# The first gate tile of the merge made during attention step 7 of a two-block transformer kernel on one Trainium2 core

## The chip, the cores and the metric

The kernel runs on one core of a Trainium2 chip. The metric is the device time of one execution in microseconds. Three runs of the kernel before took 2182.49, 2183.70 and 2183.99 us; their median is 2183.7 us.

## What is computed

The reference is two blocks in a row on a sequence of 512 tokens, 1024 features, in float32. The part that the change touches is the token mixer of the second block, which makes four branches of 256 features (pooling, Fourier, Hyena long convolution, neighbourhood attention) and merges them under sigmoid gates:

```
def token_mixer(proj, k_ctx, v_ctx, p, on_grid):
    y_pool = pool_mixer(cols(POOL_OFF, MIX_WIDTH), p['pool_w'], p['pool_scale'])
    y_fnet = fourier_mixer(cols(FNET_OFF, MIX_WIDTH))
    y_hyena = hyena_mixer(cols(HYENA_OFF, 3 * MIX_WIDTH), p)
    y_na = neighbourhood_attention(q, k, v, k_ctx, v_ctx, p['na_rpb'])
    gates = jax.nn.sigmoid(cols(GATE_OFF, N_BRANCH_2 * D_MODEL))
    merged = 0
    for b, y in enumerate((y_pool, y_fnet, y_hyena, y_na)):
        merged = merged + gates[..., b * D_MODEL:(b + 1) * D_MODEL] * (y @ p['w_branch'][b])
    return merged @ p['w_out']
```

The gate columns of the projection depend only on the normalised input of the block, not on the four branches.

## The kernel before

Activations lie transposed: features in 128 partitions, the 512 tokens along the row. A float32 product is made of three TensorE matmuls on operands split in a high and a low part (fp32r): high by high, high by low, low by high.

**The weight stream.** All weights come in 395 chunks of 128x1024 float32 (512 KB), in the order that `stream_plan` writes down. A chunk goes through four slots: SyncE's queue loads it to `raw`, ScalarE copies it to `whi` (L221, `split_high`), GpSimd makes `wlo` = raw - whi (L226, `split_low`), and TensorE uses both. Chunk c has slot c % 4. Its load waits for the `wlo` of chunk c-4, its `whi` for TensorE's last use of chunk c-4. The calls of `split_high` say only how many chunks are split at a place, not which; which ones follows from the plan. TensorE takes the chunks in the plan's order (`begin`).

**A tile.** `tile_unit` (L248 to L250) makes one output tile of 128x512 from one chunk: 8 k-tiles with 3 matmuls each, 24 matmuls into one PSUM bank. It waits for the chunk's `wlo` and until the bank's last content was taken.

**The attention steps.** `mixers_pe`, `mixers_act` and `mixers_dve` write out eight steps (n = 0 to 7: two head pairs by four query tiles) by hand, each engine in its own order. In step n, TensorE issues the scores of step n+1 (L1947), the output of step n-1 (L1983), the context scores of step n+1 (L1958), and then the transposes of step n's probabilities (L1968), which wait for VectorE to divide them (L2057). ScalarE does exp (L1993, L1994) and copies the transposes out of PSUM (L2006). The second Hyena order runs in steps 4 to 7: its products on VectorE (L1878 to L1888), and in step 7 TensorE's two back transforms (`hyena_back_pe`, L1910 to L1912), one before and one after the transposes. The seventh step is n = 6. Attention uses banks 4 to 7, and the Hyena back transforms banks 2 and 3; banks 0 and 1 held Hyena's spectrum, which VectorE has taken in step 5.

**The merge.** `merge_pe` has for each of 8 output tiles u: gate tiles 0, 1 and 2 into banks 0, 1 and 2, then the four branch products (L2167 to L2169, 24 matmuls, one chunk), then gate tile 3. The branch products wait for `ylo` number 7. `merge_act` first makes the eight `yhi` (L2185), which wait for Hyena's last output (L1931) and attention's, then splits a chunk before each sigmoid (L2193); each sigmoid also waits for `ylo` number 7. `merge_dve` makes the eight `ylo` (L2210), then gates and adds (L2220, L2224).

Of the kernel before, what the change touches and what calls it, by code (L numbers as in the profile page):

```python
# [23 lines left out]
MIX = 256  # L24
GATES2 = 4
# [96 lines left out]
def program(nc, t):  # L122
# [1698 lines left out]
    def hyena_turn_pe(q, o):  # L1821
        for m in range(2):
            q.wait_ge(*hy_dve.at(f"pq{o}", 1))
            q.wait_ge(*emptied(2 + m))
            fill(2 + m, "z turned", o, m)
            for i in range(2):
                for t in range(2):
                    ins = q.e.transpose(bank[2 + m][:, t * MIX + i * P:t * MIX + (i + 1) * P], hpq[:, i, m * 256 + t * P:m * 256 + (t + 1) * P], ident)
            ins.then_inc(*hy_pe.up("turned", o, m))
# [131 lines left out]
    def na_turn_pe(q, s):  # L1961
        p = pr[STEPS.index(s) % 2]
        for b, blocks in ((0, [(0, k) for k in range(TT)]), (1, [(1, k) for k in range(TT)]), (2, [(hh, TT + k) for hh in range(2) for k in range(MT)])):
            q.wait_ge(*na_dve.at("p", *s, 1 if b else 0))
            q.wait_ge(*emptied(TURNED[b]))
            fill(TURNED[b], "na turned", *s, b)
            for n, (hh, k) in enumerate(blocks):
                i = q.e.transpose(bank[TURNED[b]][:, n * P:(n + 1) * P], p[hh][:, k * P:(k + 1) * P], ident)  # L1968
            i.then_inc(*na_pe.up("turned", *s, b))
# [91 lines left out]
    def mixers_pe(q):  # L2061
        na_scores_pe(q, STEPS[0])
        na_ctx_pe(q, STEPS[0])
        fnet_pe(q)
        hyena_turn_pe(q, 0)
        for n, s in enumerate(STEPS):
            o = n // 4
            if n + 1 < len(STEPS):
                na_scores_pe(q, STEPS[n + 1])
            if n:  # L2070
                na_out_pe(q, STEPS[n - 1])
            if n + 1 < len(STEPS):
                na_ctx_pe(q, STEPS[n + 1])
            if n in (3, 7):
                hyena_back_pe(q, o, 0)
            elif n == 4:
                hyena_turn_pe(q, 1)
            na_turn_pe(q, s)
            if n in (0, 4):
                hyena_forward_pe(q, o)  # L2080
            elif n in (3, 7):
                hyena_back_pe(q, o, 1)
        na_out_pe(q, STEPS[-1])
# [70 lines left out]
    def merge_pe(q):  # L2154
        e = q.e
        for u in range(KT):
            for b in range(GATES2 - 1):
                tile_unit(q, ("gates", u, b), b, hhi, hlo)
            wh, wl = begin("branch", u)
            q.wait_ge(*lo_made.at("branch", u))  # L2160
            for b in range(GATES2):
                q.wait_ge(*mg_dve.at("ylo", 7))
                q.wait_ge(*emptied(4 + b))
                fill(4 + b, "branch", u, b)
                for k in range(2):
                    w = slice((2 * b + k) * P, (2 * b + k + 1) * P)
                    e.matmul(bank[4 + b][:], wh[:, w], yhi2[:, 2 * b + k, :], start=(k == 0), stop=False)  # L2167
                    e.matmul(bank[4 + b][:], wh[:, w], ylo2[:, 2 * b + k, :], start=False, stop=False)
                    i = e.matmul(bank[4 + b][:], wl[:, w], yhi2[:, 2 * b + k, :], start=False, stop=(k == 1))  # L2169
            i.then_inc(*used.up("branch", u))  # L2170
            tile_unit(q, ("gates", u, GATES2 - 1), GATES2 - 1, hhi, hlo)
        group_unit(q, [("w_out_2", i) for i in range(4)], mghi, mglo, lambda k: mg_dve.at("lo", k))
        for i in range(KT):
            if i >= 4:
                tile_unit(q, ("w_out_2", i), slot_bank("w_out_2", i), mghi, mglo)
        norm_ffn.total(q)
# [305 lines left out]
def stream_plan():  # L2482

    plan = []
    full = list(range(KT))

    def tile(name, mat, first):
        plan.append((name, mat, full, first, P))

    def rows(name, mat, first, width, k_tiles=KT):  # L2490
        nk = CHUNK // width
        for n in range(k_tiles // nk):
            plan.append((name + (n,), mat, list(range(n * nk, (n + 1) * nk)), first, width))

    sbq, sbk, sbv, mq, mk, mv, mo = (i * D for i in range(7))
    xq = 7 * D + 2 * ML_HEADS
    gate = xq + D
    for i in range(8):
        tile(("sbq", i), "w_in", sbq + i * P)
    for i in range(8):  # L2500
        tile(("sbk", i), "w_in", sbk + i * P)
        if i % 2 == 0:
            rows(("mod", i // 2), "w_mod", i // 2 * 256, 256)
    for half in range(2):
        rows(("sbv", half), "w_in", sbv + half * 512, 512)
    for h in range(SB_HEADS):
        tile(("gate0", h), "w_in", gate + h * P)
        tile(("mo", h), "w_in", mo + h * P)
        rows(("mod", 4 + h), "w_mod", (4 + h) * 256, 256)
    for u in range(KT):  # L2510
        tile(("sb_proj", u), "w_sb_proj", u * P)
    tile(("wif",), "w_if", 0)
    for i in range(8):
        tile(("mq", i), "w_in", mq + i * P)
    for i in range(8):
        tile(("mk", i), "w_in", mk + i * P)
    for half in range(2):
        rows(("mv", half), "w_in", mv + half * 512, 512)
    for h in range(ML_HEADS):
        tile(("gate1", 2 * h), "w_in", gate + D + 2 * h * P)  # L2520
        rows(("mod", 12 + h), "w_mod", (12 + h) * 256, 256)
        tile(("gate1", 2 * h + 1), "w_in", gate + D + (2 * h + 1) * P)
    for u in range(KT):
        tile(("ml_proj", u), "w_ml_proj", u * P)
    for h in range(X_HEADS):
        for k in range(2):
            tile(("xq", 2 * h + k), "w_in", xq + (2 * h + k) * P)
            if k == 0:
                rows(("mod", 16 + h), "w_mod", (16 + h) * 256, 256)
    for i in range(8):  # L2530
        tile(("memk", i), "w_mem_kv", i * P)
    for half in range(2):
        rows(("memv", half), "w_mem_kv", D + half * 512, 512)
    for h in range(X_HEADS):
        tile(("gate2", 2 * h), "w_in", gate + 2 * D + 2 * h * P)
        rows(("mod", 20 + h), "w_mod", (20 + h) * 256, 256)
        tile(("gate2", 2 * h + 1), "w_in", gate + 2 * D + (2 * h + 1) * P)
    for u in range(KT):
        tile(("x_proj", u), "w_x_proj", u * P)
    for i in range(KT):  # L2540
        tile(("w_out", i), "w_out", i * P)
    k_at = MIX * 6
    for half in range(2):
        for u in range(HALF):
            tile(("ff1", HALF * half + u), "w_ff1", (HALF * half + u) * P)
        for g in range(2):
            for n in range(HALF // 2):
                k = half * HALF + 2 * n
                plan.append((("ff2", half, g, n), "w_ff2", [k, k + 1], g * 512, 512))
    for b in range(2):  # L2550
        tile(("ctxk", b), "w_in_2", k_at + b * P)
    rows(("ctxv",), "w_in_2", k_at + MIX, MIX)

    for i in range(14):
        tile(("proj", i), "w_in_2", i * P)
    plan.append((("spec_sin",), "spec_sin", "blocks", 0, P))
    plan.append((("spec_cos",), "spec_cos", "blocks", 0, P))
    rows(("nv",), "w_in_2", k_at + MIX, MIX)
    plan.append((("fnet", 0), "fcos", [0, 1], 0, 512))
    plan.append((("fnet", 1), "fsin", [0, 1], 0, 512))  # L2560
    for o in range(2):
        for part in ("sum", "dif"):
            plan.append((("hy", o, part), "hy_" + part, "blocks", 0, P))
        for part in ("even", "odd"):
            plan.append((("hy", o, part), "hy_" + part, list(range(TT)), 0, MIX))
    for u in range(KT):
        for b in range(GATES2 - 1):
            tile(("gates", u, b), "w_in_2", 8 * MIX + b * D + u * P)
        tile(("branch", u), "w_branch", u * P)
        tile(("gates", u, GATES2 - 1), "w_in_2", 8 * MIX + (GATES2 - 1) * D + u * P)  # L2570
    for i in range(KT):
        tile(("w_out_2", i), "w_out_2", i * P)
    for i in range(FFN_TILES):
        tile(("ffn gate", i), "w_up", FFN + i * P)
        tile(("ffn up", i), "w_up", i * P)
    for g in range(2):
        for n in range(FFN_TILES // 2):
            plan.append((("down", g, n), "w_down", [2 * n, 2 * n + 1], g * 512, 512))
    return plan
# [117 lines left out]
```

## Time and profile before

| what | value |
|---|---|
| median of 3 runs | 2183.7 us |
| the profiled execution's own time | 2179.24 us |
| its span | 2177.5 us |
| TensorE (PE) busy | 2110.5 us, 97% of the span |
| ScalarE busy | 858.1 us |
| GpSimd busy | 851.2 us |
| VectorE busy | 788.3 us |
| mean granted TensorE clock | 0.985 of full speed |
| share of TensorE in the chain that ended last | 91% |

The busy time of an engine is the time with at least one instruction on it; matmuls are pipelined, so that a row's duration is longer than the distance to the next matmul. The granted clock of TensorE has two levels here, 0.5 (1.2 GHz) and 1.0 (2.4 GHz). Times in the rows are from the start of the span.

### The profile page before, as it was taken

Reading aid. Unit: us, or ns where it says so; the run is one execution under the profiler, and the core shown is the slowest. Engines: PE = TensorE matmul, PEld = TensorE weight load, DVE = VectorE, ACT = ScalarE, POOL = GpSimd, SP = SyncE. Lnnn points to the kernel's source line nnn. Section 1 sums busy time; section 2 is a strip of 40 time slices with the busy share of each in tenths; the row PEclk is TensorE's granted clock in tenths of the full one; section 3 lists DMA queues with packets and bytes.
Section 4 is the critical chain, followed back from the end, with each engine's and each line's share of the span. In section 5 each row is a group of like instructions: output and inputs, shape, how many; then the busy total and the mean of one; then the engine's idle time right before and its main releaser. Section 6 shows DMA issues by size and latency. Waiting matters only on the chain.

```text
span 2177.5 us, 23868 instructions
## 1 busy us (share of the span) xinstructions
PE 2110.5 (97%) x9990; PEld 1711.3 (79%) x9990; DVE 788.3 (36%) x1119; ACT 858.1 (39%) x1282; POOL 851.2 (39%) x351
## 2 busy tenths in 40 slices
PE   6999999999999999999999999988999999999997
PEld 5777778887778877878888886766888877888886
DVE  3002221942543324632022037677322236533202
ACT  4226664644624435443134233345422233333221
POOL 3342234541233624444444443421444442544441
PEclk9999999999999999999999999988999999999999
DMA  4332332221324433322222232321222221222221
GB/s 152 144 126 78 117 113 100 102 92 59 115 97 153 157 116 126 128 95 97 97 97 97 97 128 78 115 78 40 97 97 97 97 89 67 107 97 97 97 97 48
DMA packets 60545, 222.16 MB, mean 102 GB/s; under 512 B 6836, under 2 KB 7348, under 8 KB 60054
## 3 DMA queue, kind: packets, MB, share of 16 engines
q1 hardware_dynamic: 60438, 220.64, 27.7%
q8 instruction: 79, 1.29, 0.2%
q14 instruction: 28, 0.23, 0.0%
HBM read 218.51 MB, written 2.10 MB: 101 GB/s over the span
## 4 chain that ended last, share of the span: by engine, by line
PE 91%; DVE 6%; ACT 2%; issue 1%; POOL 1%; DMA 0%; DVEq 0%; ACTq 0%
PE bank L248 17%; PE bank L250 17%; PE bank L249 17%; PE bank L1329 4%; PE bank L1328 4%; PE bank L1327 4%; PE bank L273 2%; PE bank L274 2%; PE bank L275 2%; PE bank L291 2%; PE bank L293 2%; PE bank L292 2%; PE bank L423 1%; PE bank L572 1%; PE bank L581 1%; PE bank L806 1%
## 5 line engine op out<-in xcount | busy, mean ns | idle before, releaser
L226 POOL TENSOR_TENSOR wlo<-raw,whi 128x1024 fp32r<-128x1024 f32 x347 | 851.0, 2458 | 1292.2 <-ACT whi L221 1291.9
L248 PE MATMUL bank<-hhi,whi 128*128 128x512 f32 x1432 | 564.7, 394 | 4.2 <-DVE gu L2314 2.0
L249 PE MATMUL bank<-hlo,whi 128*128 128x512 f32 x1432 | 558.0, 390 | 0.0
L250 PE MATMUL bank<-hhi,wlo 128*128 128x512 f32 x1432 | 558.0, 390 | 0.0
L221 ACT ACTIVATE whi<-raw 128x1024 fp32r<-128x1024 f32 x347 | 364.6, 1053 | 406.3 <-PE bank L1329 198.5
L248 PEld LDWEIGHTS bank<-hhi,whi 128*128 128x128 f32 x1432 | 269.4, 188 | 67.4 <-issue 10.3
L249 PEld LDWEIGHTS bank<-hlo,whi 128*128 128x128 f32 x1432 | 269.5, 188 | 56.5 <-issue 1.5
L250 PEld LDWEIGHTS bank<-hhi,wlo 128*128 128x128 f32 x1432 | 269.2, 188 | 56.8
L1327 PE MATMUL bank<-ff_uhi,whi 128*128 128x512 f32 x256 | 99.6, 389 | 0.0
L1328 PE MATMUL bank<-ff_ulo,whi 128*128 128x512 f32 x256 | 99.6, 389 | 0.0
L1329 PE MATMUL bank<-ff_uhi,wlo 128*128 128x512 f32 x256 | 99.6, 389 | 0.0
L1327 PE MATMUL bank<-ffn_hi,whi 128*128 128x512 f32 x176 | 68.5, 389 | 0.0
L1328 PE MATMUL bank<-ffn_lo,whi 128*128 128x512 f32 x176 | 68.5, 389 | 0.0
L1329 PE MATMUL bank<-ffn_hi,wlo 128*128 128x512 f32 x176 | 68.5, 389 | 0.0
L1400 DVE TENSOR_TENSOR resid<-bank,resid 128x512 f32<-128x512 f32 x16 | 11.0, 689 | 155.7 <-PE bank L1329 155.6
L273 PE MATMUL bank<-hhi,whi 128*128 128x512 f32 x128 | 53.3, 416 | 10.6 <-DVE hlo L384 3.8
L2235 DVE SCALAR_TENSOR_TENSOR resid<-bank,mod,resid 128x512 f32<-128x512 f32 x16 | 12.0, 749 | 135.2 <-PE bank L1329 109.3
L291 PE MATMUL bank<-whi,hhi 128*128 128x512 f32 (+1 forms) x160 | 59.4, 371 | 0.8 <-ACT sb_kv L540 0.8
L2193 ACT ACTIVATE gate<-bank 128x512 f32<-128x512 f32 x32 | 19.1, 598 | 102.8 <-PE bank L250 102.7
L293 PE MATMUL bank<-wlo,hhi 128*128 128x512 f32 (+1 forms) x160 | 58.9, 368 | 0.0
L292 PE MATMUL bank<-whi,hlo 128*128 128x512 f32 (+1 forms) x160 | 58.9, 368 | 0.0
L2220 DVE TENSOR_TENSOR mg<-bank,gate 128x512 f32<-128x512 f32 x8 | 5.5, 692 | 139.3 <-PE bank L2169 139.3
(501 smaller groups left out, 3342.6 us busy)
## 6 DMA issues: line engine op xcount, KB each, us to landing
raw<-in_stream_dram SPq DMA_DIRECT2D x395, 512.0 KB, 3.6
x<-in_xT_dram SPq DMA_DIRECT2D x4, 512.0 KB, 5.2
resid<-in_xT_dram SPq DMA_DIRECT2D x1, 2048.0 KB, 7.3
out_dram<-result SPq DMA_DIRECT2D x4, 512.0 KB, 2.7
na_bias<-in_rpb_dram SPq DMA_DIRECT2D x2, 896.0 KB, 5.5
x_mem<-in_memT_dram SPq DMA_DIRECT2D x1, 1024.0 KB, 4.8
ctx<-in_ctxT_dram SPq DMA_DIRECT2D x1, 1024.0 KB, 7.5
consts<-in_consts_dram SPq DMA_DIRECT2D x1, 640.0 KB, 10.0
```

The costliest lines, as they stand in the source:

```text
L221: q.e.activation(whi[c % SLOTS][:], raw[c % SLOTS][:], ACT.Copy).then_inc(*hi_made.up(*NAMES[c]))
L226: q.e.tensor_tensor(wlo[c % SLOTS][:], raw[c % SLOTS][:], whi[c % SLOTS][:].bitcast(F32), ALU.subtract).then_inc(*lo_made.up(*NAMES[c]))
L248: e.matmul(out, wh[:, w], hi[:, k, 0:cols], start=(k == 0), stop=False)
L249: e.matmul(out, wh[:, w], lo[:, k, 0:cols], start=False, stop=False)
L250: i = e.matmul(out, wl[:, w], hi[:, k, 0:cols], start=False, stop=(k == KT - 1))
L273: e.matmul(out, wh[:, w], hi[:, k, 0:cols], start=(k == 0), stop=False)
L291: e.matmul(out, hi[:, k, tok], wh[:, w], start=(k == 0), stop=False)
L292: e.matmul(out, lo[:, k, tok], wh[:, w], start=False, stop=False)
L293: i = e.matmul(out, hi[:, k, tok], wl[:, w], start=False, stop=(k == KT - 1))
L1327: e.matmul(bank[b][:], wh[:, w], hi[:, k, :], start=(k == 0), stop=False)
L1328: e.matmul(bank[b][:], wh[:, w], lo[:, k, :], start=False, stop=False)
L1329: i = e.matmul(bank[b][:], wl[:, w], hi[:, k, :], start=False, stop=(k == nk - 1))
```

## The change

The gate tile u = 0, b = 0 is made in step n = 6, between the context scores of step 7 and the transposes of step 6, into bank 0. The merge's first round then makes only gate tiles 1 and 2 ahead of the branch products. The chunk moves in the plan to the place between `("hy", 1, "dif")` and `("hy", 1, "even")`, so the two chunks behind it move down by one.

```
             elif n == 4:
                 hyena_turn_pe(q, 1)
+            elif n == 6:
+                tile_unit(q, ("gates", 0, 0), 0, hhi, hlo)
             na_turn_pe(q, s)
...
         for u in range(KT):
-            for b in range(GATES2 - 1):
+            for b in range(1 if u == 0 else 0, GATES2 - 1):
                 tile_unit(q, ("gates", u, b), b, hhi, hlo)
...
         for part in ("sum", "dif"):
             plan.append((("hy", o, part), "hy_" + part, "blocks", 0, P))
+        if o:
+            tile(("gates", 0, 0), "w_in_2", 8 * MIX)
         for part in ("even", "odd"):
...
     for u in range(KT):
-        for b in range(GATES2 - 1):
+        for b in range(1 if u == 0 else 0, GATES2 - 1):
             tile(("gates", u, b), "w_in_2", 8 * MIX + b * D + u * P)
```

TensorE in step n = 6, before (`na_pt` are the transposed probabilities, `kctx` the context keys, `na_p` the probabilities):

```order
L1983 MATMUL bank<-na_pt_228,vctx 64x128 x4
L1958 MATMUL bank<-kctx,proj 128x256 x2
L1968 MATMUL bank<-consts,na_p_222 128x128 x4
L1968 MATMUL bank<-consts,na_p_223 128x128 x4
L1968 MATMUL bank<-consts,na_p_222 128x128 x2
```

and with the change, where these three rows stand eight times in a row before the transposes:

```order
L1983 MATMUL bank<-na_pt_228,vctx 64x128 x4
L1958 MATMUL bank<-kctx,proj 128x256 x2
L248 MATMUL bank<-hhi,whi_56 128x512
L249 MATMUL bank<-hlo,whi_56 128x512
L250 MATMUL bank<-hhi,wlo_60 128x512
```

The tile's 24 matmuls stand ahead of the transposes of step 6, and use slot 3 (`whi_56`, `wlo_60`). The back transforms of step 7 read slots 0 and 1 with the change, 3 and 0 before.

TensorE at the start of the merge, with the tile of the merge that follows the last attention output, before:

```order
L1983 MATMUL bank<-na_pt_227,na_v 64x128
L1983 MATMUL bank<-na_pt_228,vctx 64x128 x4
L248 MATMUL bank<-hhi,whi_54 128x512
L249 MATMUL bank<-hlo,whi_54 128x512
L250 MATMUL bank<-hhi,wlo_58 128x512
```

and with the change:

```order
L1983 MATMUL bank<-na_pt_227,na_v 64x128
L1983 MATMUL bank<-na_pt_228,vctx 64x128 x4
L248 MATMUL bank<-hhi,whi_55 128x512
L249 MATMUL bank<-hlo,whi_55 128x512
L250 MATMUL bank<-hhi,wlo_59 128x512
```

The merge's first tile is now gate tile 1 (slot 2); the two tiles 1 and 2, the branch products and all that follows stand as before. The instructions of VectorE, ScalarE, GpSimd and SyncE keep their order and their slots; only the chunk's content differs for three of them.

## Rows read from the trace of the kernel before

**Rows 1.** The page's first part: busy time, share of the span, instructions.
```profile
PE 2110.5 (97%) x9990; PEld 1711.3 (79%) x9990; DVE 788.3 (36%) x1119; ACT 858.1 (39%) x1282; POOL 851.2 (39%) x351
```

**Rows 2.** Busy time by stretch, all engines; PEclk is the granted clock.
```profile
core 0: us, PE busy (x) PEld busy (x) DVE busy (x) ACT busy (x) POOL busy (x), PEclk, DMA share, GB/s
1500.00:1510.00 10.00, 7.14 (x46) 4.24 (x46) 9.75 (x14) 6.72 (x16) 4.68 (x2) 0.92 0.29 107
1510.00:1520.00 10.00, 7.79 (x51) 7.03 (x52) 9.51 (x22) 5.42 (x14) 0.00 (x0) 0.57 0.00 1
1530.00:1540.00 10.00, 10.00 (x46) 8.29 (x45) 7.90 (x8) 5.95 (x10) 3.67 (x2) 1.00 0.28 106
```

**Rows 3.** Timeline of PE, steps 6 and 7: start, duration, what, [idle before <-releaser].
```profile
1507.87 2.07 PE L1958 MATMUL bank<-kctx,proj 64*128 64x256 f32 x4 [2.74 <-ACT na_p L1994]
1511.52 2.82 PE L1968 MATMUL bank<-consts,na_p 128*128 128x128 f32 x12 [1.59 <-DVE na_p L2057]
1515.03 1.97 PE L1983 MATMUL bank<-na_pt,na_v 128*64 128x128 f32 x16 [0.69 <-ACT na_pt L2006]
...
1521.12 1.47 PE L1968 MATMUL bank<-consts,na_p 128*128 128x128 f32 x12
...
1522.35 0.36 PE L1910 MATMUL bank<-whi,hy_yh 128*128 128x256 f32 x1
...
1525.40 1.09 PE L1983 MATMUL bank<-na_pt,na_v 128*64 128x128 f32 x16
```

**Rows 4.** Timeline of PE: 24 matmuls apart in a tile; neighbours at the low clock.
```profile
1527.66 0.40 PE L248 MATMUL bank<-hhi,whi 128*128 128x512 f32 x1
...
1533.11 0.39 PE L248 MATMUL bank<-hhi,whi 128*128 128x512 f32 x1
...
1445.29 0.41 PE L1863 MATMUL bank<-hy_zh,whi 128*128 128x256 f32 x1
1445.50 0.41 PE L1864 MATMUL bank<-hy_zl,whi 128*128 128x256 f32 x1
```

**Rows 5.** PE by stretches of 1 us: busy, granted clock, DMA.
```profile
1440.00:1441.00 1.00, 0.00 (x0) 0.54 0.49 180
...
1446.00:1447.00 1.00, 1.00 (x7) 0.55 0.00 0
...
1463.00:1464.00 1.00, 0.94 (x4) 0.98 0.54 98
...
1470.00:1471.00 1.00, 1.00 (x5) 0.60 0.00 0
...
1508.00:1509.00 1.00, 0.94 (x3) 0.67 0.27 111
...
1518.00:1519.00 1.00, 1.00 (x7) 0.71 0.00 0
```

**Rows 6.** Timeline of steps 6 and 7 on ACT and DVE.
```profile
1514.88 0.71 ACT L1993 ACTIVATE na_p<-na_p,small 128x512 f32<-128x512 f32 x1
...
1517.09 0.20 ACT L1994 ACTIVATION_READ_ACCUMULATOR na_p<-bank,small 128x1 f32 x1
...
1521.76 1.57 ACT L2006 ACTIVATE na_pt<-bank 128x512 f32<-128x512 f32 x3 [2.54 <-PE bank L1968]
...
1518.35 0.15 DVE L2051 TENSOR_TENSOR small<-small 128x2 f32<-128x2 f32 x1
1518.54 0.17 DVE L2053 RECIPROCAL small<-small 128x2 f32<-128x2 f32 x1
1518.74 1.15 DVE L2057 TENSOR_SCALAR na_p<-na_p,small 128x768 f32<-128x768 f32 x2
1519.81 1.29 DVE L1888 TENSOR_TENSOR hy_yl<-hy_y,hy_yh 128x512 fp32r<-128x512 f32 x2
```

**Rows 7.** Start of the merge: critical chain, DVE, ACT and POOL timelines, and line 2210.
```profile
1526.93 0.43 PE bank L248
...
1529.37 8.53 DVE L2210 TENSOR_TENSOR ylo<-proj,yhi 128x512 fp32r<-128x512 f32 x8 [0.70 <-ACT yhi L2185]
...
1537.98 1.28 ACT L2193 ACT_TABLE_LOAD   x1 [4.04 <-DVE ylo L2210]
...
1534.01 2.73 POOL L226 TENSOR_TENSOR wlo<-raw,whi 128x1024 fp32r<-128x1024 f32 x1 [3.08 <-ACT whi L221]
1540.90 7.12 POOL L226 TENSOR_TENSOR wlo<-raw,whi 128x1024 fp32r<-128x1024 f32 x3 [4.15 <-ACT whi L221]
...
L2210 DVE TENSOR_TENSOR ylo<-proj,yhi x8: 678/678/2877, 1529.4 to 1537.2; 128x512 fp32r<-128x512 f32 x8
```

More of the change, by code:

```diff
@@ L2077, in mixers_pe @@
                 hyena_turn_pe(q, 1)
+            elif n == 6:
+                tile_unit(q, ("gates", 0, 0), 0, hhi, hlo)
             na_turn_pe(q, s)
@@ L2156, in merge_pe @@
         for u in range(KT):
-            for b in range(GATES2 - 1):
+            for b in range(1 if u == 0 else 0, GATES2 - 1):
                 tile_unit(q, ("gates", u, b), b, hhi, hlo)
@@ L2563, in stream_plan @@
             plan.append((("hy", o, part), "hy_" + part, "blocks", 0, P))
+        if o:
+            tile(("gates", 0, 0), "w_in_2", 8 * MIX)
         for part in ("even", "odd"):
@@ L2566, in stream_plan @@
     for u in range(KT):
-        for b in range(GATES2 - 1):
+        for b in range(1 if u == 0 else 0, GATES2 - 1):
             tile(("gates", u, b), "w_in_2", 8 * MIX + b * D + u * P)
```

## The prediction

> **What bounds the kernel now.** I read the page's first part, then the busy time by stretch around the change, then TensorE's timeline there, the granted clock in steps of 1 us, the timelines of the other engines, and last the start of the merge. TensorE is busy 97% of the span [rows 1], so a tile that moves from one place to another is worth only what TensorE wastes at the new place. The stretch view shows such waste: between 1500 and 1520 us TensorE works 7.14 and 7.79 us of 10, and its clock is 0.57 on average in the second half, while VectorE is busy 9.75 and 9.51 us; behind 1530 TensorE is full at full clock [rows 2]. So steps 6 and 7 are bound by the round trip TensorE, ScalarE, VectorE, and the merge by TensorE. In the timeline the new place stands between L1958, which ends at 1509.94 (1507.87 + 2.07), and the transposes L1968, which start at 1511.52 after 1.59 us of waiting for the probabilities [rows 3].
>
> **What the merge loses.** A tile is 24 matmuls; 24 starts lie 5.45 us apart (1527.66 to 1533.11) [rows 4], 0.227 us each. This is what the merge gets shorter by, at full clock, if nothing else comes up there. The last attention output hands over to the first gate tile at 1526.93 [rows 7]. I call that T.
>
> **What step 6 gains.** The tile has all it needs at 1509.94: its `whi` and `wlo` are the ones split in step 4 by the same instructions that split the next chunk before, and bank 0 was last read by VectorE's products, which end before. It is not free. The clock is at 1.2 GHz when it starts: the 1 us rows show the fall at 1508.34 (0.67 of that microsecond's clock is a third of it at full and two thirds at half) and the return at 1518.58; in the two earlier cases the low level lasted from 1440.1 to 1446.9 and from 1463.96 to 1470.8, 6.8 us both times [rows 5]. At the low level two neighbouring 256-column matmuls start 0.21 us apart [rows 4], so I estimate 0.43 us for 512 columns, double the columns.
> - I take the low level to last 6.8 us, until 1515.15, as in the two cases in which TensorE had steady work once it resumed, since the tile closes the hole that stands in the third. From 1509.94 that is 5.2 us, 12.2 matmuls at 0.427; the other 11.8 at 0.227 take 2.7 us. The tile ends at 1517.8.
> - Then the transposes of step 6, which were ready long before. From the start of step 7's transposes at full clock to the last copy takes 2.21 us (1521.12 to 1521.76 + 1.57) [rows 3, 6]. With it: copies done at E + 2.2, E being the tile's end.
> - The output of step 6, 24 matmuls, takes 1.54 us at full clock, read from step 7 (1525.40 to T). The first back transform takes 3.05 (1522.35 to 1525.40, the second one's row), the transposes of step 7 1.23 (1521.12 to 1522.35), the second back transform 3.05, the output of step 7 1.54 [rows 3, 7]. With 0.05 for a handover, T comes 2.21 + 0.05 + 1.54 + 3.05 + 1.23 + 3.05 + 1.54 = 12.67 us after E, at 1530.5.
> - T moves by 1530.5 - 1526.9 = 3.6 us. So the tile of 5.45 us is put in for 3.6 us.
>
> **What waits behind it.** ScalarE's exp of step 7 stands behind the copies of step 6, so it starts at E + 2.2 and, at 2.4 us (1514.88 to 1517.29), ends at E + 4.6; VectorE then needs 0.4 for sum and reciprocal and 1.15 for the division, E + 6.2, and 1.2 for the last `hy_yl`, E + 7.5 [rows 6]. TensorE asks for them at E + 6.85 (transposes) and E + 8.1 (back transform). Both are in time, by 0.6 us, so I cost them at nothing. If that cover were gone, each microsecond counts in full. GpSimd and SyncE's queue pass nothing new here: the chunks' splits and loads keep their places, three of them carry other weights, and each slot is free no later than before.
>
> **What the merge's start loses in cover.** Before, three tiles (16.4 us) covered the chain Hyena output, `yhi`, `ylo`; with the change two do. The chain ends at T + 11.05 (ScalarE is let go at 1537.98); two tiles take 10.9 plus 0.2 for the first matmul's longer start, T + 11.1 [rows 4, 7]. So the wait ahead of the branch products is from 0 to 0.2 us; I take 0.1. Next: gate tile 3's `wlo` is the first of GpSimd's three from 1540.90 at 2.37 each, ready at T + 16.3, wanted at T + 16.55 [rows 7]. Its margin is 0.2 us, and the later chunks have 3 us and more. No cost.
>
> **The sum.** -5.45 + 3.57 + 0.1 = -1.8 us. Against the profiled execution (2179.24) that makes 2177.4. The median of the runs is 2183.7, 4.5 above that execution; the difference is carried over whole: 2181.9. Bounds: if the tile ran at full clock from its first matmul, E is 1515.4 and the change gives 4.2 us; if the low level lasted through the whole tile (24 x 0.427 = 10.25), E is 1520.2 and it costs 0.6. More than the whole tile, 5.45, cannot be gained, since nothing else is removed.
>
> **A rule against the trace.** The 1 us rows show the clock returning 4.9 us and 3.6 us after TensorE resumed (at 1442.0 and 1467.2), and only 10 us after it resumed at 1507.87, where a hole of 1.6 us follows at once [rows 3, 5]. The Trainium skill, page "TensorE: Matmul & The Clock Gate", section "What's actually happening", says that throttled is the default state and that activity releases it. By that rule the unbroken tile brings the clock back earlier than I take it; this is the first rival.
>
> **The rivals.**
> 1. *The clock returns early.* As after 1467.2, 3.6 us after TensorE resumed, at 1511.5: 3.7 matmuls at 0.427 and 20.3 at 0.227 end the tile at 1516.1, T at 1528.8, 1.9 later than before. Then -5.45 + 1.9 + 0.1 = -3.5: 2180.2. For it speaks that nothing interrupts the work; against it that L1958 itself, four small matmuls over 2.07 us, is thin work.
> 2. *The cover is too thin, and the result is slower.* The place is the wait of the branch products for `ylo` 7. Seven of the eight `ylo` would take some 0.68, but the longest took 2.88 [rows 7], beside GpSimd's `wlo` at 1534.01. If one more were held up like this, the branch products wait 2.2 us. A hole of 1.8 us stood ahead of the fall of the clock at 1463.96; with a wait from that length on TensorE may work 6.8 us at half speed, which costs 3.4. Sum: -1.8 + 2.2 + 3.4 = +3.8: 2187.5. Without the clock's fall, +0.4. It decides from 1.8 us of waiting; against it speaks that GpSimd's work there stands at the same distance from T as before. The Trainium skill, page "SBUF — State Buffer", section "SBUF: two separate sides", calls the port pair that VectorE and GpSimd share an exclusive lock, held for the whole instruction; the 2.88 us agrees.
> 3. *Nothing comes of it.* The clock stays low as long as before (to 1518.6, 10.2 us): 20.2 matmuls at 0.427 and 3.8 at 0.227, E = 1519.4, T 5.1 later than before, sum -0.2: 2183.5. The change then only moves the wait: what TensorE saves on the hole it pays for in slow matmuls. The third case in the rows speaks for it.
>
> **How the numbers follow.** Forecast 0.45, early clock 0.30, nothing 0.13, slower by thin cover 0.07, and 0.05 for a tile freer than my best bound of 4.2 us, by a clock that did not fall at all. The range reaches from the whole tile free (2183.7 - 5.45 = 2178.2) to the clock low through the whole tile together with one held-up `ylo` (0.6 + 2.2 - 0.1 = +2.7, 2186.4). A measurement of this kernel can tell about 0.2%, 4.4 us, from no change. Forecast, early clock and nothing lie within it; so does rival 2 by itself, with little room. Faster is the last case with what scatter adds, 0.07; slower is rival 2 with a second stall beside it, 0.06; the rest, 0.87, is no change that can be told.
>
> **What would show it.** In the changed profile: the tile starts at about 1509.9 with its first matmuls 0.43 apart, and ends near 1517.8 (1516.1 in rival 1, 1519.4 in rival 3); the 1.59 us wait ahead of L1968 is gone, and its 12 transposes take 1.5 instead of 2.8; T is near 1530.5; the branch products start 11.0 to 11.3 behind T. A tile that starts later than 1510, a new wait of over 0.5 us for `na_p` or `hy_yl` in step 7, or a wait for `ylo` of over 0.5 would make the reasoning wrong, as would a change of time in the merge's later rounds.

## The result and the profile after

Over 20 runs the changed kernel takes 2178.05 us (median; 2174.49 to 2181.09), the kernel before, over 20 runs with the three of above among them, 2180.77 us (2176.74 to 2183.99). The ratio is 0.9987, 95% interval 0.9982 to 0.9993, so the change makes the kernel faster by 2.8 us (1.5 to 3.9). The forecast was -1.8 us, within the interval; the time forecast, 2181.9, and the lower end of the range, 2178.2, lie above the measured median, since the three runs that I started from lie high in a spread of 7 us (the other 17 alone have a median of 2180.27).

The profiled execution has a span of 2173.4 us, 4.1 less than before. That is not the change alone. L1958 of step 6 starts at 1505.47, 2.4 us earlier than in [rows 3], with nothing changed ahead of it. And from the first branch product to the end it takes 635.8 us against 634.2 before, where a second profile of the same changed kernel (x8 below) takes 633.5. The merge itself, from its first to its last matmul of `yhi` by `whi`, takes 195.3 us against 195.2 before, so the later differences are not the change's either. So I measure the change from the start of L1958 to the first branch product: 35.44 us before (1507.87 to 1543.31), 32.18 after. The timeline of TensorE after, with start and duration in us in the first two columns; it answers to [rows 3, 7]:

```profile
1505.47 1.92 PE L1958 MATMUL bank<-kctx,proj 64*128 64x256 f32 x4 [2.73 <-ACT na_p L1994]
1507.32 0.79 PE L248 MATMUL bank<-hhi,whi 128*128 128x512 f32 x1
1507.91 0.63 PE L249 MATMUL bank<-hlo,whi 128*128 128x512 f32 x1
1508.34 0.63 PE L250 MATMUL bank<-hhi,wlo 128*128 128x512 f32 x1
1508.76 0.63 PE L248 MATMUL bank<-hhi,whi 128*128 128x512 f32 x1
...
1510.37 0.39 PE L250 MATMUL bank<-hhi,wlo 128*128 128x512 f32 x1
1510.60 0.39 PE L248 MATMUL bank<-hhi,whi 128*128 128x512 f32 x1
...
1514.03 1.47 PE L1968 MATMUL bank<-consts,na_p 128*128 128x128 f32 x12
1516.30 1.09 PE L1983 MATMUL bank<-na_pt,na_v 128*64 128x128 f32 x16 [0.79 <-ACT na_pt L2006]
...
1525.01 1.09 PE L1983 MATMUL bank<-na_pt,na_v 128*64 128x128 f32 x16
...
1537.65 0.47 PE L2169 MATMUL bank<-yhi,whi 128*128 128x512 f32 x1
```

The tile starts at once behind L1958, first 0.43 us apart, then 0.23. The 1.59 us wait ahead of L1968 is gone and the transposes take 1.47 instead of 2.82 us. Step 7 has no wait for `na_p` or `hy_yl`. The last attention output starts 19.54 us after L1958 instead of 17.53, so the tile costs 2.01 us here; the first branch product comes 12.64 us after it instead of 17.91, 5.27 us of the tile's 5.45.

The granted clock (the number behind the busy time, as in [rows 5]) and a ten-us stretch to set beside [rows 2] (its columns are PE, PEld, DVE, ACT, POOL, clock, DMA share, GB/s):

```profile
1506.00:1507.00 1.00, 0.94 (x3) 0.66 0.09 37
1507.00:1508.00 1.00, 1.00 (x3) 0.50 0.00 0
1508.00:1509.00 1.00, 1.00 (x4) 0.50 0.00 0
1509.00:1510.00 1.00, 1.00 (x4) 0.64 0.00 0
1510.00:1511.00 1.00, 1.00 (x6) 1.00 0.00 0
```

```profile
1510.00:1520.00 10.00, 9.21 (x73) 8.00 (x72) 7.04 (x15) 5.09 (x14) 0.00 (x0) 1.00 0.01 2
```

The low level lasts from 1506.3 to 1509.7, 3.4 us, where it was 10.2. The stretch 1510 to 1520 can't be set against the one of [rows 2] as it stands, since the step lies 2.4 us earlier here. The same part of the kernel before is 1512.4 to 1522.4: there TensorE is busy 9.31 us at a clock of 0.69 on average, VectorE 8.27 us; with the change TensorE is busy 9.21 us at 1.00 and VectorE 7.04 us. So behind the hole it is the clock that differs, not TensorE's busy time. At the merge ScalarE's first sigmoid waits for `ylo` until 1537.54, and TensorE starts the branch products at 1537.65:

```profile
1528.98 8.53 DVE L2212 TENSOR_TENSOR ylo<-proj,yhi 128x512 fp32r<-128x512 f32 x8 [0.70 <-ACT yhi L2187]
1537.54 0.60 ACT L2195 ACTIVATE gate<-bank 128x512 f32<-128x512 f32 x1 [2.69 <-DVE ylo L2212]
```

### The profile page after: what moved, and what is told of

It is laid out like the page before. It is cut to its first block, busy times and chain, and to the rows that moved or that the text cites. A ratio compares the mean times of both kernels' runs of the same rounds, so it can differ in the third digit from the quotient of the medians.

```text
span 2173.4 us, 23868 instructions
## 1 busy us (share of the span) xinstructions
PE 2109.0 (97%) x9990; PEld 1710.4 (79%) x9990; DVE 788.7 (36%) x1119; ACT 857.9 (39%) x1282; POOL 851.5 (39%) x351
## 4 chain that ended last, share of the span: by engine, by line
PE 91%; DVE 5%; ACT 2%; POOL 1%; issue 1%; DMA 0%; DVEq 0%; SPq 0%; ACTq 0%
PE bank L248 17%; PE bank L249 17%; PE bank L250 17%; PE bank L1328 4%; PE bank L1327 4%; PE bank L1329 4%; PE bank L273 2%; PE bank L274 2%; PE bank L275 2%; PE bank L291 2%; PE bank L293 2%; PE bank L292 2%; PE bank L423 1%; PE bank L572 1%; PE bank L338 1%; PE bank L581 1%
## 5 line engine op out<-in xcount | busy, mean ns | idle before, releaser
L248 PE MATMUL bank<-hhi,whi 128*128 128x512 f32 x1432 | 565.2, 395 | 4.2 <-DVE gu L2316 2.0
L248 PEld LDWEIGHTS bank<-hhi,whi 128*128 128x128 f32 x1432 | 269.6, 188 | 68.1 <-issue 10.5
L1327 PEld LDWEIGHTS bank<-ff_uhi,whi 128*128 128x128 f32 x256 | 48.1, 188 | 10.0
```

What stands on the lines that cost most here:

```text
L248: e.matmul(out, wh[:, w], hi[:, k, 0:cols], start=(k == 0), stop=False)
L1327: e.matmul(bank[b][:], wh[:, w], hi[:, k, :], start=(k == 0), stop=False)
```

## The experiments

All ran against the kernel before. Their intervals are near 2 us either way, so the profiles decide most of them. This table is worked out from the timelines: from the start of the L1958 group of step 6 to the start of the last attention output, from there to the first branch product, their sum, the difference of the sum from before, and the length of the low clock that falls in behind L1958's start (from the granted clock). The difference holds for this stretch of the program alone; the measured ratio is of the whole.

| kernel | to last output | to branch | sum | to before | low clock | measured ratio (interval) |
|---|---|---|---|---|---|---|
| before | 17.53 | 17.91 | 35.44 | | 10.2 | |
| the change | 19.54 | 12.64 | 32.18 | -3.3 | 3.4 | 0.9987 (0.9982 to 0.9993) |
| x8, the change again | 21.02 | 12.64 | 33.66 | -1.8 | 6.8 | 0.9987 (0.9978 to 0.9995) |
| x1, tile added | 19.51 | 17.91 | 37.42 | +2.0 | 3.4 | 1.0015 (1.0006 to 1.0023) |
| x2, merge short | 17.65 | 13.15 | 30.80 | -4.6 | 10.2 | 0.9982 (0.9973 to 0.9991) |
| x3, one step later | 23.01 | 12.64 | 35.65 | +0.2 | 10.2 | 1.0000 (0.9991 to 1.0008) |
| x4, behind the transposes | 21.09 | 12.64 | 33.73 | -1.7 | 6.8 | 0.9987 (0.9979 to 0.9996) |
| x5, two tiles | 26.64 | 13.99 | 40.63 | +5.2 | 6.8 | 1.0018 (1.0008 to 1.0027) |
| x9, two tiles, early split | 26.54 | 11.13 | 37.67 | +2.2 | 6.8 | 1.0013 (1.0004 to 1.0022) |
| x6, cut at k-tile 4 | 20.25 | 12.64 | 32.89 | -2.6 | 6.8 | 0.9983 (0.9974 to 0.9991) |
| x10, cut at k-tile 2 | 20.22 | 12.64 | 32.86 | -2.6 | 6.8 | 0.9982 (0.9973 to 0.9991) |
| x7, six matmuls added | 17.19 | 17.92 | 35.11 | -0.3 | 3.4 | 1.0002 (0.9993 to 1.0010) |

**The tile added, nothing taken.** On the kernel before:

```
+            elif n == 6:
+                extra_pe(q, 24)
             na_turn_pe(q, s)
```

where `extra_pe` writes 24 matmuls of 512 columns into bank 0 from the chunk of the first back transform.

> The kernel before, with 24 more matmuls of the gate tile's shape in step n = 6 (into bank 0, from the weights of the first back transform, never read) and nothing taken from the merge. My theory (the tile costs at this place only what the hole and the slow clock leave of it): the time from L1958's start to the last attention output grows by 2.0 us as in the changed kernel's profile, so the whole is 2.0 us slower than before (up to 3.6, if the clock comes back late). Rival (the place is worth nothing, the gain has another source): 5.45 us slower.

Measured 1.0015, +3.3 us (1.3 to 5.0). In the profile the last output comes 1.98 us later, to 0.03 us the same as in the changed kernel. So the tile's price at this place is 2.0 us with the short low clock, not 5.45; the rival's 5.45 lies outside the interval. This is the first half of the sum, by itself.

**The merge alone.** On the kernel before, the first gate tile with k-tile 0 only; it leaves out 21 of the tile's 24 matmuls, so its result is incomplete:

```
-                tile_unit(q, ("gates", u, b), b, hhi, hlo)
+                tile_unit(q, ("gates", u, b), b, hhi, hlo, ks=KT if u or b else 1)
```

> The kernel before, with the merge's first gate tile cut from 24 matmuls to 3 (k-tile 0 alone, so one gate tile is incomplete) and nothing put elsewhere. My theory (the merge gives back every matmul, since two tiles just cover the chain to ylo): 21 x 0.227 = 4.8 us faster than before. Rival (the cover is too thin and a wait for ylo takes part of it): 2 to 3 us faster, with TensorE waiting for L2210 ahead of L2167.

Measured 0.9982, -3.9 us (2.0 to 5.9), and 4.76 us less from the last output to the branch products, against 21 x 0.227 = 4.77. TensorE has no wait for `ylo`. The timing alone can't tell this from the rival's 2 to 3 us; the profile can. The merge gives back these 21 matmuls in full. It does not test the last three: of the whole tile the changed kernel gets back 5.27 us of 5.45, because there the branch products do wait for `ylo`, by some 0.2 us (its last gate matmul starts at 1537.26, the product 0.39 us later instead of 0.23).

**One step later.** On the changed kernel:

```
-            elif n == 6:
-                tile_unit(q, ("gates", 0, 0), 0, hhi, hlo)
+            if n == 7:
+                tile_unit(q, ("gates", 0, 0), 0, hhi, hlo)
             if n in (3, 7):
                 hyena_back_pe(q, o, 0)
```

> The change with the tile one step later: ahead of the first back transform of step n = 7, where TensorE waits for nothing. My theory (hole and clock make the gain): nothing is gained, -0.3 to +0.4 us against before. Rival (taking the tile out of the merge is worth something by itself): as fast as the changed kernel, -2.8 us.

Measured 1.0000 (0.9991 to 1.0008), +0.2 us in the profile. The merge is as short as in the changed kernel (12.64), and steps 6 and 7 are longer by the whole tile (23.01 - 17.53 = 5.48). The gain is the place's, not the merge's. The low clock lasts 10.2 us, as before.

**Behind the transposes.** On the changed kernel the `tile_unit` of step 6 stands behind `na_turn_pe(q, s)`.

> The change with the tile right behind the transposes of step n = 6 instead of ahead of them. The wait of 1.6 us ahead of the transposes stays, the transposes run at the low clock, and the tile covers the copies out of PSUM (0.7 us) instead. My theory: -1.7 us against before, 1 us or more slower than the changed kernel, with the clock coming back only some 3 us later than there. Rival (only the removal of waiting counts, not which): the same as the changed kernel, -2.8 us.

Measured 0.9987 (0.9979 to 0.9996), which tells nothing apart from the change. The profile has -1.7 us, as I expected, with the hole ahead of the transposes left (1.64 us) and the copies' wait gone:

```profile
1510.24 2.82 PE L1968 MATMUL bank<-consts,na_p 128*128 128x128 f32 x12 [1.64 <-DVE na_p L2057]
1512.71 0.78 PE L248 MATMUL bank<-hhi,whi 128*128 128x512 f32 x1
```

But "1 us or more slower than the changed kernel" holds only against the first profile of the changed kernel. Against its second (x8), with the same low clock of 6.8 us, the two places differ by 0.07 us. So at that clock it is the step that counts, not the side of the transposes. Whether the tile behind the transposes can also have the low clock of 3.4 us, no run shows.

**The changed kernel again.**

> The changed kernel itself once more, on the same chip as the other three and with a second profile. All theories: 0.9987 of before within the interval. For mine the low stretch in step 6 has to be short (3.4 us) in this profile too, with 32.2 us from L1958 to the first branch product; if it is 6.8 or 10.2 us long here, the early return was chance.

The ratio repeats (0.9987), the clock does not: here it is low from 1507.45 for 6.8 us. The 1 us rows, and the last slow and first fast matmuls of the tile:

```profile
1507.00:1508.00 1.00, 0.94 (x3) 0.72 0.32 127
...
1514.00:1515.00 1.00, 1.00 (x5) 0.86 0.00 0
```

```profile
1513.64 0.63 PE L250 MATMUL bank<-hhi,wlo 128*128 128x512 f32 x1
1514.07 0.49 PE L248 MATMUL bank<-hhi,whi 128*128 128x512 f32 x1
1514.40 0.39 PE L249 MATMUL bank<-hlo,whi 128*128 128x512 f32 x1
```

The sum is 33.66 us, -1.8 against before. By what I had written down, the early return was chance. The changed kernel has at least two courses at this place, -1.8 and -3.3 us. How often each occurs, two profiles can't show; the measured -2.8 us (1.5 to 3.9) holds both. In both, and in every other kernel here whose work stands in the hole, the stretch is shorter than the 10.2 us of the three profiles without it.

**Two tiles.** On the changed kernel gate tile u = 0, b = 1 goes into bank 1 ahead of the first back transform of step 7, with its chunk behind that of tile 0 in the plan.

> The change, with gate tile u = 0, b = 1 moved out of the merge too: into bank 1, ahead of the first back transform of step n = 7. Only one gate tile (5.45 us) is left to cover the chain to ylo, which ends 12.5 us after the start of the last attention output. My theory (two tiles cover it just, one does not): the time from L1958 of step 6 to the first branch product is 37.6 us, against 35.4 before and 32.2 with the change, with TensorE waiting 5.3 us for ylo; if the clock falls there, another 1.7 to 3.4. Together 2.2 to 5.6 us slower than before. Rival (a tile in step 7 costs less than its 5.45 us, or the cover is not needed): within 1 us of the changed kernel, 2.8 us faster than before.

Measured 1.0018, +3.9 us (1.7 to 5.9). The size is as expected, the place is not:

```profile
1537.42 0.79 PE L248 MATMUL bank<-hhi,whi 128*128 128x512 f32 x1 [4.00 <-POOL wlo L226]
1538.87 0.63 PE L248 MATMUL bank<-hhi,whi 128*128 128x512 f32 x1
```

TensorE does not reach the wait for `ylo`. It waits 4.0 us ahead of the one gate tile that is left, for that tile's `wlo`, since ScalarE splits the chunk only behind the last attention output (whi at 1533.64, `wlo` from 1534.77). And the clock does fall, so that the tile itself runs at half speed until 1543.6: its matmuls of L248 are 1.28 us apart (1538.87 to 1540.15), and it takes 8.46 us (1537.42 to 1545.88) instead of 5.45. The wait and the slow tile together make the 7.0 us by which the sum exceeds that of the changed kernel at the same low clock (x8).

**Two tiles, the split earlier.** On the two-tile kernel the last `split_high` of `mixers_act` moves into step 7:

```
                 hyena_product_act(q, o, 1, 0)
                 hyena_product_act(q, o, 1, 1)
+                if n == 7:
+                    split_high(q)
...
         na_out_act(q, STEPS[-1])
-        split_high(q)
```

> The kernel with two tiles moved, with ScalarE's split of the merge's first chunk brought forward from behind the last attention output into step n = 7, ahead of the copies of the transposes. In the run with two tiles TensorE waited 4.0 us for that chunk's wlo, not for ylo as I had expected. My theory now (two chains hang on the same cover, the chunk's wlo first, ylo behind it): the wait for wlo is gone and TensorE waits for ylo ahead of the first branch product instead, 5.3 us, or 3.9 if the first ylo is no longer held up beside GpSimd's wlo (0.7 instead of 2.1 us); 37.9 to 39.3 us from L1958 of step 6 to the first branch product, against 40.6; still slower than before by 2 to 4 us. Rival (only the late split cost something, the cover of ylo is not thin): 35 us or less, no wait for ylo, and as fast as before or faster.

Measured 1.0013, +2.8 us (0.9 to 4.8); the sum is 37.67 us, just under the range. The wait for the first chunk is gone, and TensorE waits 3.9 us ahead of the branch products. That is the length I had given for a wait on `ylo`, but the wait is another:

```profile
1545.69 0.50 PE L2172 MATMUL bank<-yhi,whi 128*128 128x512 f32 x1 [3.94 <-POOL wlo L226]
1538.53 4.91 DVE L2215 TENSOR_TENSOR ylo<-proj,yhi 128x512 fp32r<-128x512 f32 x8 [0.70 <-ACT yhi L2190]
1543.16 2.47 POOL L226 TENSOR_TENSOR wlo<-raw,whi 128x1024 fp32r<-128x1024 f32 x1 [15.52 <-ACT whi L221]
```

Again the last to come is a `wlo` (1545.63), now that of the branch chunk, which ScalarE splits behind the eight `yhi`; the eight `ylo` are done at 1543.44, 1.7 us after TensorE would have wanted them (1545.69 - 3.94). So several chains end close together here, and I had named the second latest twice. That one tile does not cover them is shown. Of the 3.9 us, `ylo` would account for 1.7.

**The tile cut in two.** On the changed kernel, k-tiles 0 to 3 ahead of the transposes and 4 to 7 behind them; then the same with the cut behind k-tile 1:

```
             elif n == 6:
-                tile_unit(q, ("gates", 0, 0), 0, hhi, hlo)
+                gate_half(q, 0)
             na_turn_pe(q, s)
+            if n == 6:
+                gate_half(q, 1)
```

> The change, with the tile in two halves: k-tiles 0 to 3 ahead of the transposes of step n = 6, 4 to 7 behind them, so that the second half covers the copies out of PSUM for which TensorE waits 0.8 us in the changed kernel's profile. My theory: the wait for L2006 is gone and 0.8 us with it, -3.6 us against before by the comparison of the changed kernel, 31.4 us from L1958 of step 6 to the first branch product in the profile, if the clock comes back as early. Rival (the chain through ScalarE's exp and VectorE's division then ends last and eats it): no difference from the changed kernel, with a wait for na_p or hy_yl in step 7.

> The change with the tile cut behind k-tile 1: 6 matmuls ahead of the transposes of step n = 6 and 18 behind them. My theory: the copies are covered as in the cut at k-tile 4, so the time from L1958 to the first branch product is the same, 32.9 us where the low stretch is 6.8 us long and 31.4 where it is 3.4 us long, 0.8 us less than the uncut tile with the same stretch. Rival (a shorter first part lets the transposes, ScalarE's exp and VectorE's division start earlier, and this chain still counts): 0.5 us or more less than the cut at 4.

Measured 0.9983 (0.9974 to 0.9991) and 0.9982 (0.9973 to 0.9991), -3.7 and -3.9 us. Both profiles have a low clock of 6.8 us and 32.89 and 32.86 us, 0.8 less than x8 with the same stretch. The copies' wait is gone, and where the cut lies makes no difference. In the profiles this is faster than the kernel before, and than the changed kernel at the same low clock; the changed kernel's first profile, with a low clock of 3.4 us, is shorter still (32.18). The intervals of the timings overlap with that of the change, so the timing does not show that the cut is worth anything.

```profile
1512.92 1.68 PE L1968 MATMUL bank<-consts,na_p 128*128 128x128 f32 x12
...
1517.27 0.99 PE L1983 MATMUL bank<-na_pt,na_v 128*64 128x128 f32 x14
```

**Six matmuls in the hole.** On the kernel before, `extra_pe(q, 6)` in step 6.

> The kernel before, with 6 matmuls of 512 columns added in the hole of step n = 6 and nothing taken away. My theory (work in the hole brings the clock back early): at the low clock they end at 1512.5 on the time of the profile before, 1 us behind the point where the transposes became ready, the clock is back at about that time instead of 6 us later, the transposes and the attention output run at full clock, and the program is 1.2 us faster than before although it does more; the low stretch at this place is 3.4 us long instead of 10.2. Rival (the clock's return does not depend on filling the hole): low stretch 10.2 us, 1 to 1.5 us slower.

The clock behaves as expected: low for 3.4 us. The time does not: 1.0002 (0.9993 to 1.0010), which can't tell 0 from -1.2 us, but -0.3 us in the profile. Where the rest went:

```profile
1509.78 1.47 PE L1968 MATMUL bank<-consts,na_p 128*128 128x128 f32 x12
1512.04 1.09 PE L1983 MATMUL bank<-na_pt,na_v 128*64 128x128 f32 x16 [0.79 <-ACT na_pt L2006]
...
1515.34 0.35 PE L1910 MATMUL bank<-whi,hy_yh 128*128 128x256 f32 x1 [1.76 <-DVE hy_t L1879]
```

```profile
1514.51 0.68 DVE L1879 TENSOR_TENSOR hy_t<-bank,hy_ks 128x512 f32<-128x512 f32 x1
```

The first back transform goes into banks 2 and 3, which VectorE's last product L1879 still reads until 1515.19. It starts 9.99 us behind L1958 (1505.35). The kernel before has the same:

```profile
1517.03 0.68 DVE L1879 TENSOR_TENSOR hy_t<-bank,hy_ks 128x512 f32<-128x512 f32 x1
...
1517.85 0.55 PE L1910 MATMUL bank<-whi,hy_yh 128*128 128x256 f32 x1
```

There it started 9.98 us behind 1507.87, with no wait before it in the profile: TensorE's slow work had just filled the time that VectorE takes. In all twelve profiles this L1879 starts 9.15 or 9.16 us behind L1958, and so ends 9.84 behind it, whatever TensorE does in between. An early clock is worth nothing by itself in this step; it only makes room, which the tile fills.

## Why the forecast was right in direction and wrong in its level

- **The place and the price of the tile.** Start behind L1958, 0.43 us a matmul at the low clock (0.42 to 0.43 measured), hole gone, transposes at full clock: as forecast. In x8 the tile ends 10.04 us behind L1958's start, forecast 9.9 (1517.8 less 1507.87), and the sum is -1.8, the forecast's own number. In the first profile it ends after 8.56 us, and the sum is -3.3, against -3.5 of rival 1. So the step "I take the low level to last 6.8 us" is one of two courses that both occur. That term was too firm: 3.57 us for the tile, where the two profiles show 3.5 and 2.0.
- **The clock.** With the hole filled the low level lasted 3.4 us (the change, x1, x7) or 6.8 us (x8, x5, x6, x9, x10), with nothing put into this part of the step 10.2 us (before, x2, x3). x4, which keeps the hole and has the tile behind it, has 6.8 too, so it need not be the hole that the work fills. What decides between 3.4 and 6.8 us is open. The Trainium skill ("TensorE: Matmul & The Clock Gate", "What's actually happening") says that throttled is the default state and that activity releases it; the traces agree in that every profile with more work in this place has the shorter stretch.
- **What waits behind.** From the tile's end to the last output I had 11.13 us; it is 10.98 in both profiles of the change. The margins on exp, division and `hy_yl` held. What I missed is the wait on the banks of the back transform: VectorE's products fix its earliest start 10 us behind L1958. TensorE needs 1.85 + 2.27 + 1.46 = 5.6 us there without the tile (L1958, transposes to output with the copies' wait of 0.79 in it, output, from the rows after), so I estimate the room for a tile at 4.4 us. The tile takes 6.71 us in the first profile (1507.32 to 1514.03), 2.3 more than the room, and the first back transform, now wholly at full clock, gives back 0.3 (2.97 us instead of 3.27): that is the measured 2.0. This did not change the sum, since the tile is longer than the room, but it is the reason why the tile is cheap, rather than the hole of 1.59 us that I had put first.
- **The cover at the merge.** Forecast 0 to 0.2 us of wait; 12.64 - 1.54 = 11.10 us from T to the first branch product, as reckoned, with `ylo` done 0.1 us before. x5 and x9 show that one tile less of cover does cost: against x8, with the same low clock in step 6, their sums are 7.0 and 4.0 us longer. In x5 that is a wait of 4.0 us and a gate tile slowed by 3.0; in x9 it is the wait of 3.9, and a low clock of 3.4 us falls in behind the first branch product. Rival 2, which had a wait there bring the clock down (3.4 us for it), had the kind of damage right, but in the changed kernel the wait for `ylo` is 0.2 us and the clock stays up, and in x5 and x9 another chain comes last.
- **Rival 3** (nothing comes of it) falls with the ratio 0.9987, whose interval ends at 0.9993.
- **The level.** This is the step that failed, and that put the time outside the range: "the difference is carried over whole": I took the median of three runs, 2183.7, as the kernel's time, 4.5 us above the profiled execution. Over 20 runs it is 2180.77, 1.5 above it; the profiled execution with 2179.24 was nearer to that than the median of three was. With 2180.77 the forecast is 2179.0, the range 2175.3 to 2183.5, and the measured 2178.05 lies in it. A second step failed with it: I held 4.4 us to be the least that a measurement of this kernel can tell and gave 0.87 to a change that can't be told. With 20 runs of each the interval is 1.5 to 3.9 us, which leaves out no change at all. And the range ended at 2186.4 although rival 2 by itself gave 2187.5.
- **Luck.** That the sum of the forecast lies in the measured interval is in part luck: the measured value holds two courses, of which the forecast had one.

## What to carry to other kernels

Work that only depends on early inputs is worth moving into a step that is bound by a round trip between engines, but its price there is its length less the room that the slowest engine of the step leaves, not less the hole that one wait shows; look for the next dependence behind the hole, banks included. Control it with the same work added and nothing taken, and with the same work moved to a step without room: here 2.0 us (at a low clock of 3.4) and 5.5 us. And before a margin of cover is spent, list every chain that ends under it: here the weights' `wlo` came later than the chain that I had taken for the last.

## What the runs showed that was not expected

**Identical code runs at different clocks.** Ahead of step 6 the two programs have the same instructions, yet L1958 starts at 1507.87 and 1505.47. Up to there the low level has another length in two places. Before, and then after (PEclk is the third number from the right):

```profile
600.00:610.00 10.00, 8.91 (x29) 0.66 0.39 148
680.00:690.00 10.00, 10.00 (x60) 0.83 0.52 193
```

```profile
600.00:610.00 10.00, 8.70 (x36) 0.83 0.43 157
680.00:690.00 10.00, 10.00 (x64) 1.00 0.54 210
```

In the second profile of the change it is low at 927 instead of 682. Over the twelve profiles L1958's start varies from 1505.25 (x5) to 1508.89 (x1). The runs of one kernel differ by 7 us; that this is a part of it fits, but only the profiled executions have such rows. It is why the local distances above, not the spans, carry the reading.

**GpSimd holds VectorE up.** The eight `ylo` take 8.53 us in the kernel before and after, and 4.91 us in x9, where a `wlo` runs beside them for the last 0.3 us only: 3.6 us less. Two of the eight are held up, for 2.88 and 2.11 us against 0.68 (2.2 + 1.4 = 3.6), each beside a `wlo`; rival 2 had reckoned with one. The Trainium skill ("SBUF — State Buffer", "SBUF: two separate sides") calls the port pair that VectorE and GpSimd share an exclusive lock; the two long operations agree.
